# Where the own rows' first layer norm gets its weight and bias: VectorE behind the memory attention, or GpSimd behind the last prefix state

## The chip, the cores and the metric

The kernel runs on one Trainium2 chip, on 8 of its cores at once, which run the same program on other data. A time is the device time of the slowest core, in microseconds (us). A core has TensorE (PE, the matrix engine), VectorE (DVE), ScalarE (ACT), GpSimd (POOL) and SyncE (SP), which here only issues transfers. Each engine runs its own list of instructions in order and waits on semaphores that the others raise.

## The reference, cut to what matters

One decoding step of a hybrid layer for a prompt of 512 rows and 8 samples of 8 rows, in float32. Of it:

```
x    = layer_norm(x, ln0_w, ln0_b)
proj = x @ w_in                            # sq, sk, sv, hq, hf, hi, hg, mq and three branch gates
sw   = window attention; hg = gated linear recurrence (states of 128x128, 4 heads); mx = attention over 256 memory rows
mix  = sum of sigmoid(gate_k) * (branch_k @ w_up_k)
h    = layer_norm(ALPHA * x + mix @ w_o, ln1_w, ln1_b)
y    = layer_norm(ALPHA * h + (silu(h @ w_gate) * (h @ w_up)) @ w_out, ln2_w, ln2_b)
```

The normed x is needed twice: transposed, for the projections, and as rows, for `ALPHA * x`. The change is about the rows.

## The kernel before

Each core computes 72 own rows (64 of the prompt, 8 of one sample) through the whole layer, and of the up to 448 prompt rows before its own the parts that its recurrence and window need ("prev", "pre_..."). A matmul in float32 is made of three passes over high and low halves (`three`, lines 556 to 560: weights low times rows high, and so on; the profile's lines 558, 559 and 560).

The weights come as 72 slabs of 128x2048 (1 MB). For each, SP issues the load into a ring of five buffers, later nine (`MORE_FROM` tells from which slab on each further one counts, and a further one waits for the tile that lay there before); ScalarE copies the high half ("split u", line 1092, in the profile line 1057, w_hi), VectorE subtracts it to get the low half ("rest u", line 1354, w_lo, 128x2048), and TensorE multiplies ("mm name i"). There are four buffers for high halves. `LATE_AT` says behind which slab SP also issues the loads of the window bias, caches and masks, sample memory and state.

The order of everything else is written out by hand. `AFTER` lists, behind each slab's matmuls, the steps that follow; `schedule()` (lines 147 to 176) turns it into one list of steps, and each engine runs its part of each step in that order, but for the few steps that `MOVED` sets elsewhere on one engine. Steps that matter here:

- "ev x": the result of projection x leaves PSUM. For hf, ScalarE copies it to rows; "turn hf": TensorE transposes these (line 650), ScalarE applies tanh, VectorE forms the decay F and the keys HK (lines 1413 to 1418).
- "pre_f h", "pre_g h", "pre_k h", "pre_state h": the prefix's forget gate of head h on TensorE (24 matmuls of 448 columns), its decay on VectorE (tiles prev_k at `roww0`), its transposed keys on ScalarE (tiles prev_k_rows, also over `roww0`), and its state.
- "level l" on GpSimd (lines 1001 to 1042) and "pairs l" on TensorE and VectorE: the recurrence inside the own rows.
- "mx_scores", "mx_norm", "mx_probs", "mx_values": memory attention. Its probabilities lie in the same 8 KB, `roww0`, as the rows of layer norm weight and bias (ROWW, ROWB).
- "hg_out", "hg_norm", "turn_hg": the recurrence's output, normed and transposed.
- "ev up_xy": VectorE multiplies a branch by its gate and adds it to the sum (lines 1526 to 1538); "mix i": TensorE transposes the sum (tile gate_rows_sw, line 650), ScalarE and VectorE form its halves. "states": the new states (line 892). "o": the output projection, whose results VectorE adds to `ALPHA * x` (`sums`, line 1281).
- "filler n": `FILLERS[n]` matmuls of the identity with itself (lines 665 to 673).
- "root": a small Sqrt on ScalarE, which loads the table for it.

The own rows are normed without weight and bias early on ("norm own", tile x_rows), which the transposes read; ScalarE applies weight and bias to the transposed copy. For the rows, GpSimd does it in its "level 6" step: it waits for the last prefix state to leave PSUM (line 1012), loads ln0's weight and bias to 72 partitions (lines 1013 and 1014), waits for both, multiplies and adds over 72x1024 (lines 1016 and 1017), and then issues the loads of ln1's (lines 1019 and 1020). "ev o0" on VectorE waits for it (line 1541).

## Time and profile before

| | |
|---|---|
| median of 3 runs | 337.59 us (336.15 to 362.57) |
| the profiled execution | 338.39 us |
| span of its slowest core (7), first to last instruction | 336.6 us |
| spans of its 8 cores | 330.8 to 336.6 us |
| busy: TensorE, VectorE, ScalarE, GpSimd | 312.6, 250.8, 204.3, 42.2 us |
| DMA | 84.05 MB, mean 250 GB/s |

The profile is of one execution. In a timeline row stand the start, the duration, the engine, the line of the kernel, the operation, the tiles as out<-in, the shapes, how many instructions are merged, and in brackets the idle time ahead with the instruction that ended it. A trailing q (DVEq) means the engine's sequencer. TensorE's matmuls overlap: the distance between starts tells more than a duration. PEclk is the granted clock of TensorE as a share of 2.4 GHz.

### The profile page before, as it was taken

The numbers are of one execution on the slowest core, as the hardware profiler recorded it, in microseconds if no ns is written. First come the engines' busy times: TensorE is split into PE (matmuls) and PEld (weight loads), VectorE is DVE, ScalarE is ACT, GpSimd is POOL, SyncE is SP. The second block draws the span as 40 slices with busy tenths as digits, with TensorE's granted clock in tenths as the row PEclk, the third lists the DMA queues.
The fourth block names the chain that finished last, engine by engine and source line by source line (L and its number), as shares of the span: only waits on it lengthen the run. The fifth ranks groups of instructions, "written<-read, shape, count | busy, mean of one in ns | idle before, by whom it ended". The sixth has DMA issues, their size and how long they took to land.

```text
span 336.6 us, 4434 instructions; the slowest of 8 cores (330.8 to 336.6 us)
## 1 busy us (share of the span) xinstructions
PE 312.6 (93%) x1686; PEld 225.5 (67%) x1686; DVE 250.8 (74%) x277; ACT 204.3 (61%) x262; POOL 42.2 (13%) x58
## 2 busy tenths in 40 slices
PE   8668989998999999999999998989899999999991
PEld 3567847967675678778877565668466666666891
DVE  1446878644575764587668799789999999999954
ACT  2435798567965843544776485271879577689600
POOL 3000001100003000424036067010100000000000
PEclk9979999999999999899999999699999999999997
DMA  6999989693423629964799989849899999999401
GB/s 76 271 284 334 345 285 315 186 326 128 133 118 125 251 65 304 350 221 184 248 316 320 286 308 309 226 153 344 270 319 334 354 339 339 349 346 338 152 2 35
DMA packets 15562, 84.05 MB, mean 250 GB/s; under 512 B 1967, under 2 KB 3613, under 8 KB 6836
## 3 DMA queue, kind: packets, MB, share of 16 engines
q1 hardware_dynamic: 14356, 81.05, 73.3%
q0 software_dynamic: 1040, 2.64, 2.9%
q8 instruction: 14, 0.23, 0.3%
q10 hardware_dynamic: 144, 0.07, 0.1%
q14 instruction: 8, 0.07, 0.1%
HBM read 82.72 MB, written 1.15 MB: 249 GB/s over the span
## 4 chain that ended last, share of the span: by engine, by line
PE 71%; DVE 9%; DMA 7%; ACT 6%; SPq 4%; issue 2%; DVEq 0%; ACTq 0%
PE bank L558 20%; PE bank L559 20%; PE bank L560 20%; DMA w_raw<-in_weights 7%; DVE w_lo L1354 5%; SPq L939 3%; ACT w_hi L1057 2%; PE bank L650 1%; PE bank L862 1%; PE bank L892 1%; SPq L935 1%; PE bank L671 1%; ACT prev_x L1111 1%; PE bank L750 1%; ACT own_x L1111 1%
## 5 line engine op out<-in xcount | busy, mean ns | idle before, releaser
L1354 DVE TENSOR_TENSOR w_lo<-w_raw,w_hi 128x2048 fp32r<-128x2048 f32 (+2 forms) x78 | 168.5, 2183 | 43.2 <-ACT w_hi L1057 42.3
L1057 ACT ACTIVATE w_hi<-w_raw 128x2048 fp32r<-128x2048 f32 (+2 forms) x78 | 137.0, 1780 | 28.4 <-DMA w_raw<-in_weights 15.0
L558 PE MATMUL bank<-w_hi,own_lo 128*72 128x512 f32 (+1 forms) x104 | 41.2, 396 | 2.1 <-DVE w_lo L1354 1.1
L560 PE MATMUL bank<-w_hi,own_hi 128*72 128x512 f32 (+1 forms) x104 | 40.4, 388 | 0.0
L559 PE MATMUL bank<-w_lo,own_hi 128*72 128x512 f32 (+1 forms) x104 | 40.3, 387 | 0.0
L558 PE MATMUL bank<-w_hi,h_lo 128*72 128x512 f32 x88 | 35.1, 399 | 1.8 <-issue 1.6
L560 PE MATMUL bank<-w_hi,h_hi 128*72 128x512 f32 x88 | 34.7, 394 | 0.0
L559 PE MATMUL bank<-w_lo,h_hi 128*72 128x512 f32 x88 | 34.6, 394 | 0.0
L558 PEld LDWEIGHTS bank<-w_hi,own_lo 128*72 128x72 f32 x104 | 14.9, 143 | 10.5 <-issue 1.9
L558 PE MATMUL bank<-w_hi,hidden_lo 128*72 128x256 f32 (+1 forms) x66 | 21.0, 318 | 0.0
L560 PE MATMUL bank<-w_hi,hidden_hi 128*72 128x256 f32 (+1 forms) x66 | 21.0, 318 | 0.0
L559 PE MATMUL bank<-w_lo,hidden_hi 128*72 128x256 f32 (+1 forms) x66 | 20.9, 317 | 0.0
L560 PEld LDWEIGHTS bank<-w_hi,own_hi 128*72 128x72 f32 x104 | 14.9, 143 | 8.7
L559 PEld LDWEIGHTS bank<-w_lo,own_hi 128*72 128x72 f32 x104 | 14.9, 143 | 7.4
L558 PEld LDWEIGHTS bank<-w_hi,h_lo 128*72 128x72 f32 x88 | 12.4, 141 | 9.2 <-issue 2.5
L560 PEld LDWEIGHTS bank<-w_hi,h_hi 128*72 128x72 f32 x88 | 12.5, 142 | 7.9
L559 PEld LDWEIGHTS bank<-w_lo,h_hi 128*72 128x72 f32 x88 | 12.5, 142 | 6.8
L558 PE MATMUL bank<-mem_hi,w_lo 128*128 128x256 f32 x32 | 10.1, 315 | 5.4 <-ACT w_hi L1057 2.8
L1177 ACT ACTIVATE silu_rows<-bank 72x256 f32<-72x256 f32 x11 | 4.2, 382 | 14.9 <-PE bank L560 14.9
L558 PE MATMUL bank<-w_hi,prev_lo 128*128 128x512 f32 (+1 forms) x32 | 11.7, 365 | 0.9 <-DVE win_probs L1431 0.9
L1111 ACT ACTIVATE prev_x<-bank,ln_wb 128x128 f32<-128x128 f32 (+1 forms) x32 | 11.6, 441 | 0.8 <-PE bank L686 0.8
L558 PE MATMUL bank<-prev_hi,w_lo 128*128 128x448 f32 x32 | 12.0, 374 | 0.0
(296 smaller groups left out, 566.9 us busy)
## 6 DMA issues: line engine op xcount, KB each, us to landing
w_raw<-in_weights SPq DMA_DIRECT2D x68, 1024.0 KB, 9.1
w_raw<-in_weights SPq DMA_DIRECT2D x6, 512.0 KB, 15.6
prev_rows<-in_x_prev SPq DMA_DIRECT2D x3, 512.0 KB, 16.5
w_raw<-in_weights SPq DMA_DIRECT2D x4, 256.0 KB, 8.1
ln_w_rows<-in_ln_w POOLq DMA_DIRECT2D x3, 288.0 KB, 7.0
ln_b_rows<-in_ln_b POOLq DMA_DIRECT2D x3, 288.0 KB, 11.2
mem_raw<-in_mem_T SPq DMA_DIRECT2D x4, 128.0 KB, 7.7
mem_raw<-in_mem_T SPq DMA_DIRECT2D x2, 256.0 KB, 8.5
```

Source lines behind the costliest of these rows:

```text
L558: pe.matmul(out, al, bh, start=start, stop=False, skip_group_check=True)
L559: pe.matmul(out, ah, bl, start=False, stop=False, skip_group_check=True)
L560: return pe.matmul(out, ah, bh, start=False, stop=stop, skip_group_check=True)
L650: mm = pe.transpose(bank[:, n * h:n * h + n], src[0:n, P * h:P * h + P], IDENT[0:n, 0:n])
L671: pe.matmul(bank[:, 0:P], IDENT[:], IDENT[:], start=True, stop=True)
L750: mm = pe.matmul(bank[:, 0:P], PKT[h % 2][:, t, :], VP[t][:, cols], start=(t == 0), stop=(t == len(PREV) - 1))
L862: mm = pe.matmul(bank[0:T, T * h:T * h + T], ek[:, h, :], eq[:, h, :], start=True, stop=True, skip_group_check=True)
L939: sp.dma_start(raw[:, n * p:n * p + n], a["weights"][u][:, n * p:n * p + n]).then_inc(event, 16)
L1057: return act.activation(dst, src, ACT.Copy)
L1111: ins = act.activation(x[:, k, :], bank_of(name)[:, n * k:n * k + n], ACT.Identity, bias=LN0[:, KT + 4 * i + k:KT + 4 * i + k + 1], scale= ...
L1177: act.activation(SG[i % 2][:], bank_of(name)[0:T, 0:256], ACT.Tanh, scale=0.5).then_inc(S["silu"], 1)
L1354: dve.tensor_tensor(WL[SLOT[u]][:, k, :], RAW[SLOT[u]][:, k, :], f32(WH[HI[u]][:, k, :]), ALU.subtract).then_inc(w_lo, 1)
```

## The change

VectorE gets a step "x0_rows" that waits for the rows of ln0's weight and bias and does the two passes over x_rows. It stands behind "turn hf". The two loads are issued by GpSimd in its "mx_values" step, once TensorE has finished the memory attention's values and the place is free. GpSimd's "level 6" keeps the multiplications of the recurrence and the wait for the last prefix state, and issues the loads of ln1 there. ScalarE's first "pre_k", which writes into the same place, waits for x0_rows; "ev o0" no longer does. The loads of ln0 and ln1 stay on GpSimd's queue.

With it the written order changes in many places: "turn hf" comes ahead of "pre_f 0", which goes behind gate_sw1's first half; "pairs 0" goes ahead of gate_sw1's second half; "pre_state 2", "pairs 5", "pairs 6" and "pre_state 3" go behind one more up projection each; "ev kv" goes ahead of "split 9" on ScalarE; "hg_norm" goes behind "rest 32" on VectorE; "root 1" goes ahead of the hg gates; "ev o0" goes behind "rest 39". The second of the four further buffers counts from slab 21 on instead of 20, so that slab 20 takes the buffer of slab 7, free after "pre_v 3", and slab 21 the one that waits for "mx_values". The window bias is loaded behind slab 12 instead of 9, the state behind slab 10 instead of 12. Filler 1 has no matmuls any more.

```diff
--- before.py
+++ after.py
@@ -64,43 +64,44 @@
 
 
 
-MORE_FROM = [12, 20, 22, 34]
+MORE_FROM = [12, 21, 22, 34]
 WARM_UP = 5
 PREV_AFTER = {1: [0], 2: [1], 4: [2, 3]}
-LATE_AT = [9, 9, 8, 12]
-FILLERS = [0, 6, 15, 6]
+LATE_AT = [12, 9, 8, 10]
+FILLERS = [0, 0, 15, 6]
 OWN_AFTER = 0
 
 
 AFTER = {
-    "memK": [[("stats", "own"), ("inv", 4, 5), ("std", 4, 5), ("stats", 0), ("norm", "own")], [("ev", "memK"),
+    "memK": [[("std", 4, 5), ("stats", "own"), ("inv", 4, 5), ("norm", "own")], [("ev", "memK"), ("stats", 0),
               ("stats", 1)]],
     "memV": [[("filler", 3), ("inv", 0, 2), ("std", 0, 2), ("xT", "own")], []],
-    "sq": [[("norm", 0)], [("ev", "memV"), ("stats", 2), ("ev", "sq")]],
-    "hi": [[("xT", 0), ("stats", 3)], [("turn", "sq"), ("norm", 1)]],
-    "kv": [[("ev", "kv"), ("ev", "hi"), ("kv_prev",), ("pre_v", 0), ("inv", 2, 4), ("norm", 2), ("std", 2, 4),
-            ("turn", "kv")]],
+    "sq": [[("norm", 0)], [("ev", "memV"), ("ev", "sq")]],
+    "hi": [[("stats", 2), ("xT", 0), ("ev", "kv")], [("turn", "sq"), ("norm", 1)]],
+    "kv": [[("stats", 3), ("kv_prev",), ("ev", "hi"), ("pre_v", 0), ("inv", 2, 4), ("std", 2, 4),
+            ("turn", "kv"), ("norm", 2)]],
     "hq": [[("xT", 1), ("ev", "hq"), ("sw_scores",)], [("xT", 2), ("pre_v", 1)]],
-    "mq": [[("ev", "mq"), ("norm", 3), ("turn", "hq"), ("sw_norm",)], [("pre_v", 2), ("turn", "mq"),
+    "mq": [[("norm", 3), ("ev", "mq"), ("turn", "hq"), ("sw_norm",)], [("pre_v", 2), ("turn", "mq"),
             ("sw_probs",), ("xT", 3)]],
-    "hg": [[("mx_scores",), ("sw_values",)], [("pre_v", 3), ("mx_norm",)]],
-    "gate_sw0": [[("ev", "hg"), ("mx_probs",)], [("ev", "gate_sw0"), ("mx_values",)]],
-    "hf": [[("ev", "hf"), ("filler", 0)], [("pre_f", 0), ("turn", "hf")]],
-    "gate_sw1": [[("pre_g", 0), ("ev", "gate_sw1")], [("pairs", 0), ("pre_f", 1), ("pre_g", 1), ("level", 0),
-                  ("level", 1)]],
-    "gate_mx0": [[("pre_k", 0), ("pairs", 1)], [("pre_f", 2), ("pairs", 2), ("pre_g", 2), ("pre_k", 1)]],
-    "gate_mx1": [[("ev", "gate_mx0")], [("level", 2), ("pre_f", 3), ("level", 3), ("pre_state", 0),
-                  ("ev", "gate_mx1"), ("pre_k", 2)]],
-    "up_sw0": [[("pre_g", 3), ("pre_state", 1), ("pairs", 3), ("root", 0), ("pre_k", 3), ("ev", "up_sw0"),
-                ("pairs", 4), ("pre_state", 2)]],
-    "up_sw1": [[("level", 4), ("pairs", 5), ("level", 5)]],
-    "up_mx0": [[("ev", "up_sw1"), ("pre_state", 3), ("level", 6), ("ev", "up_mx0"), ("pairs", 6)]],
-    "up_mx1": [[]],
+    "hg": [[("mx_scores",), ("sw_values",)], [("mx_norm",), ("pre_v", 3)]],
+    "gate_sw0": [[("mx_probs",)], [("ev", "gate_sw0"), ("filler", 0), ("ev", "hg"), ("mx_values",)]],
+    "hf": [[], [("ev", "hf"), ("turn", "hf"), ("x0_rows",)]],
+    "gate_sw1": [[("pre_f", 0), ("pre_g", 0), ("pairs", 0)], [("pre_f", 1), ("level", 0), ("pre_g", 1),
+                  ("ev", "gate_sw1")]],
+    "gate_mx0": [[("pre_k", 0), ("pairs", 1)], [("pre_f", 2), ("pairs", 2), ("pre_g", 2), ("pre_k", 1),
+                  ("level", 1), ("level", 2)]],
+    "gate_mx1": [[], [("level", 3), ("ev", "gate_mx0"), ("ev", "gate_mx1"), ("pre_f", 3), ("pre_state", 0),
+                  ("pre_k", 2)]],
+    "up_sw0": [[("pre_g", 3), ("pre_state", 1), ("pairs", 3), ("pre_k", 3), ("ev", "up_sw0"), ("pairs", 4),
+                ("root", 0)]],
+    "up_sw1": [[("level", 4), ("level", 5)]],
+    "up_mx0": [[("pre_state", 2), ("pairs", 5), ("ev", "up_sw1"), ("level", 6), ("ev", "up_mx0")]],
+    "up_mx1": [[("pairs", 6), ("pre_state", 3)]],
     "gate_hg0": [[("ev", "up_mx1"), ("hg_out",), ("turn_keys",), ("hg_norm",)], []],
-    "gate_hg1": [[("turn_hg",)], [("ev", "gate_hg0")]],
-    "up_hg0": [[("filler", 1), ("root", 1), ("ev", "gate_hg1"), ("ev", "up_hg0")]],
+    "gate_hg1": [[("turn_hg",)], [("ev", "gate_hg1"), ("root", 1), ("ev", "gate_hg0")]],
+    "up_hg0": [[("filler", 1), ("ev", "up_hg0")]],
     "up_hg1": [[("mix", 0), ("ev", "up_hg1"), ("states",)]],
-    "o": [[("mix", 1), ("new_states",)], [("ev", "o0")], [("ev", "o1")], [("ev", "o2"), ("filler", 2),
+    "o": [[("mix", 1), ("new_states",)], [], [("ev", "o0"), ("ev", "o1")], [("ev", "o2"), ("filler", 2),
            ("ln1",), ("rest", 40), ("ln1_end",)]],
     "ff0": [[], [("ev", "ff0")]],
     "ff1": [[], [("ev", "ff1"), ("hid", 0)]],
@@ -185,16 +186,16 @@
         ("ev", "gate_hg1"): ("split", 35),
         ("hid", 10): ("root", 2),
         ("split", 27): ("pre_f", 3),
-        ("hid", 2): ("rest", 49),
         ("turn_hg",): ("split", 34),
         ("split", 28): ("pre_k", 3),
+        ("hid", 2): ("mm", "ff4", 0),
+        ("ev", "gate_hg0"): ("rest", 35),
     },
     "dve": {
         ("rest", 63): ("ev", "ff10"),
         ("hid", 8): ("rest", 63),
-        ("pre_g", 0): ("split", 21),
         ("rest", 13): ("norm", 3),
-        ("rest", 71): ("ev", "out1"),
+        ("hg_norm",): ("rest", 32),
     },
     "pool": {},
 }
@@ -992,6 +993,11 @@
                     pool.wait_ge(S["xT_lo"], 2 + 2 * len(PREV))
                     for i, x in enumerate((XPH, XPL)):
                         pool.tensor_copy(XPT[:, :, n * i:n * i + n], x[:, :, t0:t0 + n]).then_inc(S["tail"], 1)
+                elif what == "mx_values":
+
+                    full(pool, "mx_values")
+                    load("rows0_in", ROWW[0:T, :], a["ln0_w"].unsqueeze(0).to_broadcast([T, D]))
+                    load("rows0_in", ROWB[0:T, :], a["ln0_b"].unsqueeze(0).to_broadcast([T, D]))
                 elif what == "pre_f" and rest[0] == 0:
                     pool.memset(AS[:], 0.0).then_inc(S["pairs_zero"], 1)
                     for x in EQ + EK:
@@ -1010,12 +1016,6 @@
                         pool.tensor_tensor(HQ[:], HQ[:], F[:], ALU.mult).then_inc(S["fr_done"], 1)
                         pool.tensor_tensor(R[:], R[:], HK[:], ALU.mult).then_inc(S["kd_done"], 1)
                         freed(pool, "pre_state_3")
-                        load("rows0_in", ROWW[0:T, :], a["ln0_w"].unsqueeze(0).to_broadcast([T, D]))
-                        load("rows0_in", ROWB[0:T, :], a["ln0_b"].unsqueeze(0).to_broadcast([T, D]))
-                        pool.wait_ge(S["rows0_in"], 32)
-                        step(pool.tensor_tensor(XN[:], XN[:], ROWW[0:T, :], ALU.mult))
-                        pool.tensor_tensor(XN[:], XN[:], ROWB[0:T, :], ALU.add).then_inc(S["x0_rows"], 1)
-                        pool.wait_ge(S["x0_rows"], 1)
                         load("rows1_in", ROWW[0:T, :], a["ln1_w"].unsqueeze(0).to_broadcast([T, D]))
                         load("rows1_in", ROWB[0:T, :], a["ln1_b"].unsqueeze(0).to_broadcast([T, D]))
                         continue
@@ -1128,6 +1128,8 @@
                 elif what == "pre_k":
 
                     h = rest[0]
+                    if h == 0:
+                        act.wait_ge(S["x0_rows"], 1)
                     full(act, f"pre_k_{h}")
                     if h >= 2:
                         full(act, f"pre_state_{h - 2}")
@@ -1410,6 +1412,10 @@
                     dve.scalar_tensor_tensor(out=KD[h % 2][:, NPREV:512], in0=f[:, t0:NPREV], scalar=1.0,
                                              in1=c[:, 7 + t0:7 + NPREV], op0=ALU.subtract, op1=ALU.mult)\
                         .then_inc(S["pre_k_done"], 1)
+                elif what == "x0_rows":
+                    dve.wait_ge(S["rows0_in"], 32)
+                    step(dve.tensor_tensor(XN[:], XN[:], ROWW[0:T, :], ALU.mult))
+                    dve.tensor_tensor(XN[:], XN[:], ROWB[0:T, :], ALU.add).then_inc(S["x0_rows"], 1)
                 elif what == "turn" and rest[0] == "hf":
                     freed(dve, "turn_hf")
                     for h in range(4):
@@ -1537,8 +1543,6 @@
                         if br == 2:
                             dve.engine_nop().then_inc(S["mix_done"], 1)
                     elif name in ("o0", "o1", "o2"):
-                        if name == "o0":
-                            dve.wait_ge(S["x0_rows"], 1)
                         sums(name, bank_of(name), XN, T, 5, int(name[1]))
                         if name == "o2":
                             dve.wait_ge(S["rows1_in"], 32)
```

## Rows read from the trace of the kernel before

**Rows 1.** The profile page: the span, and the chain of work that ended last

```profile
span 336.6 us, 4434 instructions; the slowest of 8 cores (330.8 to 336.6 us)
...
PE 71%; DVE 9%; DMA 7%; ACT 6%; SPq 4%; issue 2%; DVEq 0%; ACTq 0%
```

**Rows 2.** Span and mean granted TensorE clock of each core: core 4

```profile
core 4: 335.9 us, clock 0.973
```

**Rows 3.** Timeline of TensorE, slowest core (7), 204 to 220 us

```profile
204.45 1.06 PE L671 MATMUL bank<-ident 128*128 128x128 f32 x8
...
205.71 0.47 PE L558 MATMUL bank<-w_hi,branch_lo_hg 128*72 128x512 f32 x1
...
208.31 0.40 PE L560 MATMUL bank<-w_hi,branch_hi_hg 128*72 128x512 f32 x1
210.73 0.47 PE L650 MATMUL bank<-ident,gate_rows_sw 72*128 72x72 f32 x4 [2.02 <-DVEq L1538]
...
219.24 0.41 PE L650 MATMUL bank<-ident,gate_rows_sw 72*128 72x72 f32 x4
```

**Rows 4.** Timeline of VectorE, core 7, 196 to 211 us

```profile
196.00 4.48 DVE L1354 TENSOR_TENSOR w_lo<-w_raw,w_hi 128x2048 fp32r<-128x2048 f32 x2
...
200.90 8.40 DVE L1354 TENSOR_TENSOR w_lo<-w_raw,w_hi 128x2048 fp32r<-128x2048 f32 x2
209.22 0.67 DVE L1532 SCALAR_TENSOR_TENSOR gate_rows_hg<-gate_rows_hg,bank 72x512 f32<-72x512 f32 x1
209.93 0.69 DVE L1536 TENSOR_TENSOR gate_rows_sw<-gate_rows_sw,gate_rows_hg 72x512 f32<-72x512 f32 x1
```

**Rows 5.** Timeline of GpSimd, core 7

```profile
135.00 0.57 POOL L1035 TENSOR_TENSOR decayed_q<-hg_q,decay_in 128x144 f32<-128x144 f32 x1 [28.97 <-DVE hg_k L1418]
...
196.21 6.54 POOL L1016 TENSOR_TENSOR x_rows<-x_rows,ln_w_rows 72x1024 f32<-72x1024 f32 x1 [11.93 <-DMA ln_b_rows<-in_ln_b]
202.83 4.32 POOL L1017 TENSOR_TENSOR x_rows<-x_rows,ln_b_rows 72x1024 f32<-72x1024 f32 x1
```

**Rows 6.** Timeline of GpSimd, core 5

```profile
191.25 2.41 POOL L1016 TENSOR_TENSOR x_rows<-x_rows,ln_w_rows 72x1024 f32<-72x1024 f32 x1 [11.05 <-DMA ln_b_rows<-in_ln_b]
```

**Rows 7.** Timeline of TensorE, core 4, 200 to 218 us

```profile
200.28 0.43 PE L558 MATMUL bank<-w_hi,own_lo 128*72 128x512 f32 x1 [0.96 <-DVE w_lo L1354]
...
210.39 0.47 PE L650 MATMUL bank<-ident,gate_rows_sw 72*128 72x72 f32 x4 [0.24 <-DVEq L1538]
...
217.67 0.41 PE L650 MATMUL bank<-ident,gate_rows_sw 72*128 72x72 f32 x4
```

**Rows 8.** Timeline of TensorE, core 5, 206 to 213 us

```profile
206.65 0.47 PE L650 MATMUL bank<-ident,gate_rows_sw 72*128 72x72 f32 x4 [0.24 <-DVEq L1538]
...
212.33 0.42 PE L650 MATMUL bank<-ident,gate_rows_sw 72*128 72x72 f32 x4
```

**Rows 9.** Busy us by window, core 7: length, PE, PEld, DVE, ACT, POOL, PEclk, DMA, GB/s

```profile
211.00:220.00 9.00, 8.66 (x36) 5.91 (x33) 5.97 (x5) 2.52 (x3) 0.00 (x0) 0.62 0.74 195
```

**Rows 10.** Timeline of TensorE, core 7, around the step hf

```profile
122.01 0.44 PE L558 MATMUL bank<-w_hi,own_lo 128*72 128x512 f32 x1
...
127.59 0.37 PE L558 MATMUL bank<-prev_hi,w_lo 128*128 128x448 f32 x1
...
132.55 0.47 PE L650 MATMUL bank<-ident,proj_rows 72*128 72x72 f32 x4
```

**Rows 11.** Timeline of ScalarE, core 7, around the step hf

```profile
127.79 0.60 ACT L1057 ACTIVATE proj_rows<-bank 72x512 f32<-72x512 f32 x1 [3.38 <-PE bank L560]
```

**Rows 12.** Timeline of VectorE, core 7, around the step hf

```profile
131.19 2.29 DVE L1354 TENSOR_TENSOR w_lo<-w_raw,w_hi 128x2048 fp32r<-128x2048 f32 x1 [4.45 <-ACT w_hi L1057]
```

**Rows 13.** DMA times to landing: bias load of 175 to 225 us

```profile
DMA to landing us min/median/max: 11.2/11.8/12.4
```

**Rows 14.** DMA times to landing: all weight slabs

```profile
DMA to landing us min/median/max: 4.7/9.2/24.5
```

**Rows 15.** Busy time by window, core 7, feed-forward stage

```profile
240.00:320.00 80.00, 79.99 (x388) 51.63 (x387) 77.84 (x66) 62.31 (x55) 0.00 (x0) 1.00 0.93 317
```

## The prediction, made before the changed kernel was run

> **What bounds the kernel now.** The page comes first. The span of the slowest core is 336.6 us, and 71% of the chain that ended last is TensorE [rows 1]. In the feed-forward stage the windows view shows TensorE busy for 79.99 of 80 us at full clock [rows 15]: nothing can be won there, and nothing there can absorb a delay. So whatever moves the start of that stage moves the end of the kernel by as much, and the question is what the change does to TensorE's own timeline between 120 and 240 us.
>
> That timeline, read second, has one hole that the change aims at. After the last matmul of up_hg1 (start 208.31) TensorE waits 2.02 us for VectorE before the transposes of mix 0 at 210.73 [rows 3]. VectorE's timeline says why: two passes that form the low halves of weight slabs (w_lo, 128x2048) take 4.48 us together at 196.00, but 8.40 us at 200.90 [rows 4]. GpSimd's timeline lies beside it: the two passes over x_rows run from 196.21 to 207.15 [rows 5], and its multiplication takes 6.54 us there and 2.41 us on core 5, where it came ahead of VectorE's passes [rows 5, 6]. The two engines hold each other up. After the hole TensorE's clock is granted at 0.62 of full over 211 to 220 us [rows 9], a mixture of its levels of 1.2 and 2.4 GHz.
>
> The other cores are read third, since the time is that of the slowest. Core 4 ends at 335.9 us [rows 2], only 0.7 us ahead of core 7. There the same collision shows as two smaller waits, 0.96 and 0.24 us [rows 7].
>
> **The change part by part.** All times below are core 7's, from the profiled execution: 338.39 us, which is 1.8 us more than its span, and 0.8 us above the median of 337.59 us.
>
> *The collision goes.* GpSimd's two passes leave this stretch and nothing else runs there on GpSimd. VectorE's two passes at 200.90 then cost 4.48 instead of 8.40 us, and end at 205.4 instead of 209.3. Behind them come 0.67 and 0.69 us [rows 4], so the sum of the branches is ready at 206.8. TensorE will want it at 207.3 (208.54, the end of the last up_hg1 matmul's slot, less the filler below). The wait disappears, with 0.5 us to spare: -2.0 us on core 7, -1.2 us (0.96 + 0.24) on core 4. What is late next is the start of o 0, which needs the low half of mix 0 behind one more w_lo pass; that ends about 209.5, when TensorE has just finished the 16 small matmuls of "states".
>
> *Filler 1 goes.* Its six matmuls on the identity hold TensorE from 204.45 to 205.71: -1.26 us [rows 3]. They had cover only while TensorE waited for VectorE anyway; with the wait gone they would have been pure cost, with the wait kept their removal would be worth nothing. So 0 to -1.26, and -1.26 is taken, as it goes with the first term.
>
> *The clock behind the hole.* From the transposes of mix 0 to those of mix 1 TensorE does the same work on each core: 8.51 us on core 7 (210.73 to 219.24, [rows 3]), 7.28 on core 4 (210.39 to 217.67, [rows 7]), 5.68 on core 5 (206.65 to 212.33, [rows 8]). Core 7's waited 2.02 us ahead of it; cores 4 and 5 both waited 0.24 us, and only one of them slowed. So without the wait the stretch can cost 5.68 or 7.28: -2.8 or -1.2 us on core 7, -1.6 or 0 on core 4. The full clock is taken as a little likelier, as there is then no wait on TensorE from turn_hg to mix 0.
>
> *The moved passes on VectorE.* Two tensor_tensor passes of 72x1024: between 0.69 us for 512 columns and 2.24 for 2048 [rows 4], about 1.2 us each, 2.4 together. VectorE stands idle here for 4.45 us ahead of 131.19 [rows 12]. Taken at 0. Behind them on VectorE stand the w_lo pass of slab 21 and the decay steps of head 0; the first reader is TensorE's gate_mx0. Without cover the cost is 2.4 us.
>
> *The new wait for the bias rows.* GpSimd now issues both loads when the memory attention's values are done, near 122.3. Two loads in the old place landed 11.2 to 12.4 us after issue [rows 13], so by about 135; VectorE is ready for them near 130.7. It then stands for up to 4 us, and slab 21 is ready by 140. TensorE needs it at 144.7: from 128.5 come two transposing and pair steps of some 0.8 us, two own half-chunks of 2.79 us (24 matmuls from 122.01 to 127.59) and two prefix steps of 4.96 (127.59 to 132.55) [rows 10]. Taken at 0; the other end is in the rivals.
>
> *The hf transposes move ahead of the prefix step.* Before, pre_f 0 covered ScalarE's copy of hf. Now TensorE has nothing between the last hf matmul (127.59) and the transposes, which need that copy: it starts at 127.79 and takes 0.60 us [rows 10, 11]. TensorE stands until 128.45: +0.9 us. This is the one new stall that can be read off with certainty.
>
> *The rest of the order.* Slab 20 takes the buffer that pre_v 3 frees, so its load starts some 10 us earlier, and 21 takes the late one: the order on SP's queue stays, and slab 20 was not waited for by TensorE. ScalarE's ev kv moves ahead of split 9 and delays it by about 5 us, but pre_v 0 (some 5.5 us on TensorE) stands between it and hq 0, which reads that slab. The window bias is loaded behind slab 12 instead of 9, over 10 us ahead of the window scores that read it. The Sqrt table step (root 1) ahead of the gates lets ScalarE load a table again behind them, in its idle time ahead of ln1. VectorE's rest 32 ahead of hg_norm delays that by one w_lo pass, which TensorE's two half-chunks of gate_hg just cover. ev o0 behind rest 39 leaves VectorE's total the same. Each is taken at 0; together they could be -1 to +2 us, since some margins are under 1 us. The loads of the ln1 rows go out at once behind the last prefix state, where those of ln0 stood.
>
> *A rule beside these rows.* GpSimd's x_rows pass takes 6.54 us beside VectorE's w_lo passes and 2.41 us ahead of them [rows 5, 6]. The Trainium skill, "SBUF — State Buffer", section "Who interferes with whom", says that a VectorE instruction with two SBUF inputs and a GpSimd instruction that reads SBUF exclude each other, each for the whole length of the other; the trace agrees. The rule speaks against the new place as well: the moved passes have two SBUF inputs, and GpSimd's level 0 and 1 steps now run near 131 to 136 us. An estimate by that page: four instructions of VectorE (two w_lo, two x_rows), each held by one of GpSimd's of 0.57 us [rows 5], are 2.3 us, so that slab 21 is ready by 142.3 instead of 140; the sum stays, and the point of rival 4 moves from 17.5 to some 15 us after issue.
>
> *The sum.* Core 7: -2.0 - 1.26 - 2.8 + 0.9 = -5.2, 331.4 us; with the short slow stretch of core 4 kept, 333.0. Core 4: -1.2 - 1.26 - 1.6 + 0.9 = -3.2, 332.7; with its slow stretch kept, 334.3. The slowest core is then at 332.7 us; 1.8 us around the span and 0.8 us from the profiled run to the median give 333.7 us, 1.2% less than 337.59. The other cores ended earlier before and win at least as much as core 4.
>
> **The rivals.**
> 1. *The clock still falls on the slowest core.* The small matmuls of "states" remain, and core 4 slowed after a wait of only 0.24 us; core 5 with the same wait did not. Time: 334.3 + 1.0 = 335.3 us.
> 2. *Another VectorE wait takes the place of the old one.* The margins at mix 0 (0.5 us) and at hg_norm are thin, and VectorE stays nearly full from 196 to 240 us. Then only the filler is won and hf's 0.9 is paid: 336.6 - 1.26 + 0.9 = 336.2, about 337.2 us.
> 3. *More than forecast.* All cores keep the full clock, and core 4 loses its lag, so that core 7's 331.4 or less sets the end: with a little from earlier slabs 330.5 us. Against it speaks that core 4 gains no more than 3.2 us by its own rows.
> 4. *Slower: the bias rows land late.* VectorE stops at x0_rows, and behind it the w_lo of slab 21, which gate_mx0 reads at 144.7. It needs 2.4 + 2.2 us after the landing, so a landing after 140, 17.5 us after issue, is the point from which it costs. The rows say 12.4 at most for such a load [rows 13], but a weight slab once took 24.5 [rows 14]; then landing at 146.8 holds TensorE for 6.8 us, and a fall of the clock like core 7's adds 2.8: 331.4 + 9.6 = 341.0, about 342 us.
> That the change does not do what it says is left without a chance: the wait of o0 for the two passes is gone from the code, and ScalarE's prefix keys, 10 us behind them, wait in its place.
>
> **How the numbers follow.** Forecast 0.43, rival 1 0.27, rival 2 0.13, rival 3 0.12, rival 4 0.05. The range of 330.5 to 338.0 us holds all but rival 4 and the ends of the others. Faster by over 2% means under 330.8 us, slower means over 344.3; about 2% is what a measurement of this kernel can tell from no change. Faster 0.12 (rival 3), within 2% 0.85, slower 0.03 (the far end of rival 4).
>
> **What would show it.** Right: the two w_lo passes ahead of the hg gates take about 4.5 us, no idle time of TensorE ahead of mix 0, mix 0 to mix 1 in 5.7 us, a new idle time of 0.9 us ahead of hf's transposes, x_rows passes of about 1.2 us on VectorE near 133 us, first feed-forward matmul 3 to 5 us earlier, the stage behind it as long as before. Wrong: TensorE waiting for w_lo ahead of gate_mx0, a wait for VectorE at mix 0 or at hg's transposes, or the feed-forward stage stretched by waits for slabs.

## The result, and the profile of the changed kernel

Four runs each, in turns on one chip: 332.4 us median for the changed kernel, 337.8 for the kernel before, a ratio of 0.987 with a 95% interval of 0.984 to 0.990. (One run of the kernel before, at 362.6 us, was slow and counts in the median but not in the ratio, which is therefore not the quotient of the medians.) That is 1.3% less time, within the 2% that were to be told apart. Measured again later, beside other runs, the ratio was 0.983 (0.980 to 0.986). The forecast of 333.7 us was 1.3 us too high. The profiled execution took 332.4 us.

The page and the view of the cores, against [rows 1, 2]: the span fell from 336.6 to 330.6 us, and the chain of work is TensorE's to 77 instead of 71%.

```profile
span 330.6 us, 4409 instructions; the slowest of 8 cores (326.9 to 330.6 us)
...
PE 77%; DMA 7%; SPq 6%; ACT 4%; DVE 4%; issue 2%; DVEq 0%; ACTq 0%
```

```profile
core 4: 330.6 us, clock 0.987
...
core 7: 330.6 us, clock 0.987
```

TensorE's timeline on core 7, where [rows 3] had the hole. The transposes of mix 0 start 2.9 us earlier, with no idle time ahead of them, and those of mix 1 follow in 5.35 us instead of 8.51 (5.7 forecast).

```profile
207.82 0.42 PE L651 MATMUL bank<-ident,gate_rows_sw 72*128 72x72 f32 x4
...
213.17 0.42 PE L651 MATMUL bank<-ident,gate_rows_sw 72*128 72x72 f32 x4
```

VectorE's timeline there, against [rows 4]: the pair of w_lo passes takes 4.49 us, as forecast, where it took 8.40, and the sum of the branches (second row) is done at 206.82, one microsecond before TensorE takes it at 207.82.

```profile
201.01 4.49 DVE L1356 TENSOR_TENSOR w_lo<-w_raw,w_hi 128x2048 fp32r<-128x2048 f32 x2
...
206.13 0.69 DVE L1542 TENSOR_TENSOR gate_rows_sw<-gate_rows_sw,gate_rows_hg 72x512 f32<-72x512 f32 x1
```

One more wait went away with the earlier sum. In the kernel before, TensorE also waited ahead of o 0, just behind mix 0, on five of the eight cores. TensorE and VectorE on core 4 of the kernel before:

```profile
213.29 0.42 PE L558 MATMUL bank<-w_hi,mix_lo 128*72 128x512 f32 x1 [0.26 <-ACT w_hi L1057]
```

```profile
212.53 0.45 DVE L1330 SCALAR_TENSOR_TENSOR mix_lo<-bank,mix_hi 128x288 fp32r<-128x288 f32 x1
```

The profile names ScalarE's w_hi, but that pass belongs to slab 37, and o 0 reads slab 35. What o 0 does read is the low half of mix 0 (mix_lo), and on each of the five cores it starts 0.31 us behind the end of that. In the changed kernel mix_lo is done 0.8 us ahead of o 0, and no core waits there.

GpSimd's timeline, against [rows 5]: from the issue of a load at 186.92 to 217.19 us it does nothing.

```profile
186.92 0.53 POOL L972 DMA_DIRECT2D ln_b_rows<-in_ln_b  x1
217.19 0.82 POOL L972 DMA_DIRECT2D out_state_p<-state_prev  x1 [29.74 <-DVEq L1493]
```

Two windows of core 7, columns as in [rows 9]: the 9 us behind mix 0 have the full clock (1.00 instead of 0.62), and the feed-forward window of [rows 15] is as full as it was.

```profile
208.10:217.10 9.00, 7.86 (x46) 5.46 (x44) 7.98 (x15) 5.68 (x5) 0.00 (x0) 1.00 0.89 281
240.00:320.00 80.00, 80.00 (x415) 54.18 (x414) 76.14 (x65) 56.43 (x51) 0.00 (x0) 1.00 0.86 296
```

The early part shows the two prices. First TensorE at hf, core 7, against [rows 10]: the transposes now wait for ScalarE's copy. From start to start it is 1.07 us, where two matmuls in a row are 0.23 apart, so the new stall is some 0.85 us (0.9 forecast).

```profile
127.68 0.39 PE L561 MATMUL bank<-w_hi,own_hi 128*72 128x512 f32 x1
128.75 0.47 PE L651 MATMUL bank<-ident,proj_rows 72*128 72x72 f32 x4 [0.68 <-ACT proj_rows L1057]
```

Then VectorE on core 4, against [rows 12], and the DMA view of what was issued there from 122 to 124 us (KB each, median us to landing). The passes take 1.22 us each here, but the rows landed 15.8 us after issue, where core 7's had landed after at most 12.4 in the old place [rows 13], and VectorE stood for 8.0 us instead of the 4 that were forecast. On the other cores it stood for 0.9 to 5.7. Over the eight cores the load of the bias rows took 10.9 to 13.3 us in the old place and 10.3 to 15.8 in the new one.

```profile
130.72 0.31 DVE L1424 TENSOR_SCALAR hg_k<-decay_in 128x288 f32<-128x288 f32 x1
139.04 1.22 DVE L1417 TENSOR_TENSOR x_rows<-x_rows,ln_w_rows 72x1024 f32<-72x1024 f32 x1 [8.02 <-DMA ln_b_rows<-in_ln_b]
140.30 1.22 DVE L1418 TENSOR_TENSOR x_rows<-x_rows,ln_b_rows 72x1024 f32<-72x1024 f32 x1
141.44 2.28 DVE L1356 TENSOR_TENSOR w_lo<-w_raw,w_hi 128x2048 fp32r<-128x2048 f32 x1
```

```profile
w_raw<-in_weights SPq DMA_DIRECT2D x4, 1024.0 KB, 15.4
ln_w_rows<-in_ln_w POOLq DMA_DIRECT2D x1, 288.0 KB, 10.6
ln_b_rows<-in_ln_b POOLq DMA_DIRECT2D x1, 288.0 KB, 15.8
```

Slab 21's low half was then ready at 143.72; TensorE starts gate_mx0 at 144.96, without a wait. The margin was 1.2 us, not 5.

One stall was not forecast at all. TensorE and VectorE on core 4, ahead of hg_out:

```profile
188.31 0.40 PE L561 MATMUL bank<-w_hi,own_hi 128*72 128x512 f32 x1
189.22 0.41 PE L882 MATMUL bank<-hg_v_rows,pairs 72*72 72x128 f32 x2 [0.51 <-issue]
```

```profile
185.68 2.29 DVE L1356 TENSOR_TENSOR w_lo<-w_raw,w_hi 128x2048 fp32r<-128x2048 f32 x1
187.89 0.49 DVE L1479 COPY_PREDICATED pairs<-level_masks,bank 72x288 f32<-72x288 int32 x1
```

The profile calls the 0.51 us "issue". But VectorE's masked copy of the last pairs ends at 188.38, 0.07 us after TensorE's last matmul started, and hg_out reads it. In the order before, this copy stood ahead of the w_lo pass. Why TensorE starts only 0.84 us behind the end of the copy is not shown.

**Core 4, stretch by stretch.** Lengths between the starts of TensorE's steps in its timelines, us:

| stretch | before | after | difference | forecast |
|---|---|---|---|---|
| start to mx_values | 118.37 | 118.82 | +0.45 | 0 |
| mx_values to up_sw | 50.83 | 50.35 | -0.48 | +0.9 |
| up_sw to hg_out | 19.55 | 20.05 | +0.50 | 0 |
| turn_hg to mix 0 | 11.48 | 8.61 | -2.87 | -2.46 |
| mix 0 to first feed-forward matmul | 21.78 | 19.87 | -1.91 | -1.6 |
| from there to the end | 103.74 | 102.73 | -1.01 | 0 |

The differences make -5.3 us (hg_out to turn_hg, left out here, takes 10.2 us in both), the -3.2 us of the forecast are its last column. Three of them are not the change's: the start to mx_values takes from 113.5 to 118.8 us over the cores of either trace, core 4's clock was granted at half for 3.4 us near 122 us in the execution before and not in the one after (this is worth about 1.5 us: over two profiles of the changed kernel this stretch takes 50.2 to 50.4 us on the eight cores without such a fall and 51.7 to 51.8 on the eight with one), and at 0.81 for 9 us of the feed-forward stage, also before only (1.0 us).

### The profile page after: what moved, and what is told of

Same layout as the page of the kernel before. It is cut to its first block, busy times and chain, and to the rows that moved or that the text cites. A ratio compares the mean times of both kernels' runs of the same rounds, so it can differ in the third digit from the quotient of the medians.

```text
span 330.6 us, 4409 instructions; the slowest of 8 cores (326.9 to 330.6 us)
## 1 busy us (share of the span) xinstructions
PE 306.7 (93%) x1674; PEld 221.9 (67%) x1674; DVE 249.1 (75%) x279; ACT 204.4 (62%) x262; POOL 32.3 (10%) x56
## 4 chain that ended last, share of the span: by engine, by line
PE 77%; DMA 7%; SPq 6%; ACT 4%; DVE 4%; issue 2%; DVEq 0%; ACTq 0%
PE bank L559 22%; PE bank L561 22%; PE bank L560 22%; DMA w_raw<-in_weights 7%; SPq L940 4%; ACT w_hi L1057 2%; DVE w_lo L1356 1%; PE bank L863 1%; PE bank L751 1%; PE bank L651 1%; SPq L948 1%; PE bank L672 1%; ACT prev_x L1111 1%; SPq L936 1%; PE bank L893 1%
## 5 line engine op out<-in xcount | busy, mean ns | idle before, releaser
L1356 DVE TENSOR_TENSOR w_lo<-w_raw,w_hi 128x2048 fp32r<-128x2048 f32 (+2 forms) x78 | 164.6, 2130 | 40.4 <-ACT w_hi L1057 39.4
L559 PEld LDWEIGHTS bank<-w_hi,h_lo 128*72 128x72 f32 x88 | 12.4, 141 | 9.2 <-issue 2.5
L559 PEld LDWEIGHTS bank<-mem_hi,w_lo 128*128 128x128 f32 x32 | 7.5, 233 | 7.9 <-ACT w_hi L1057 4.1
## 6 DMA issues: line engine op xcount, KB each, us to landing
ln_w_rows<-in_ln_w POOLq DMA_DIRECT2D x3, 288.0 KB, 10.2
ln_b_rows<-in_ln_b POOLq DMA_DIRECT2D x3, 288.0 KB, 12.6
```

The costliest lines, as they stand in the source:

```text
L559: pe.matmul(out, al, bh, start=start, stop=False, skip_group_check=True)
L1356: dve.tensor_tensor(WL[SLOT[u]][:, k, :], RAW[SLOT[u]][:, k, :], f32(WH[HI[u]][:, k, :]), ALU.subtract).then_inc(w_lo, 1)
```

## The experiments

Each was timed against the kernel before, and the ratio stands with its interval. For the small terms the lengths of TensorE's stretches are read from the traces, on cores whose clock did not fall there. In the first four runs (E1, E2, E3 and E7) the granted clock was at 0.81, between its two levels, for some 45 to 75 us of the feed-forward stage (the kernel before took 348.9 us beside them), so only ratios and earlier stretches are read from them.

**E1: the passes back on GpSimd, all else as changed.**

```
-    "hf": [[], [("ev", "hf"), ("turn", "hf"), ("x0_rows",)]],
+    "hf": [[], [("ev", "hf"), ("turn", "hf")]],
...
                         freed(pool, "pre_state_3")
+                        load("rows0_in", ROWW[0:T, :], ...)
+                        load("rows0_in", ROWB[0:T, :], ...)
+                        pool.wait_ge(S["rows0_in"], 32)
+                        step(pool.tensor_tensor(XN[:], XN[:], ROWW[0:T, :], ALU.mult))
+                        pool.tensor_tensor(XN[:], XN[:], ROWB[0:T, :], ALU.add)
```

> The changed kernel with only the two x_rows passes and their loads put back where they were: on GpSimd, behind the last prefix state; the order of everything else stays the changed one. Theory (the collision of GpSimd's passes with VectorE's w_lo passes is what held TensorE ahead of mix 0, and the new order does not remove it): on most cores TensorE waits 1 to 2 us for VectorE ahead of mix 0, the stretch mix 0 to mix 1 takes 6.5 to 8.5 us on some, one of GpSimd's two passes takes over 4 us, time 335.0 us (333.8 to 337). Rival (the rest of the new order alone removes the wait): no wait of TensorE ahead of mix 0, 332.0 to 333.0 us.

Measured: ratio 1.006 (1.002 to 1.011), slower than the kernel before. up_hg to mix 0 took 8.6 us on all eight cores, and the clock fell to half behind it on all eight. GpSimd, VectorE and TensorE on core 7:

```profile
197.50 4.40 POOL L1017 TENSOR_TENSOR x_rows<-x_rows,ln_w_rows 72x1024 f32<-72x1024 f32 x1 [10.88 <-DMA ln_b_rows<-in_ln_b]
201.97 4.34 POOL L1018 TENSOR_TENSOR x_rows<-x_rows,ln_b_rows 72x1024 f32<-72x1024 f32 x1
```

```profile
197.35 2.28 DVE L1355 TENSOR_TENSOR w_lo<-w_raw,w_hi 128x2048 fp32r<-128x2048 f32 x1
199.55 0.45 DVE L1329 TENSOR_TENSOR branch_lo_hg<-bank,branch_hi_hg 128x288 fp32r<-128x288 f32 x1
200.04 8.43 DVE L1355 TENSOR_TENSOR w_lo<-w_raw,w_hi 128x2048 fp32r<-128x2048 f32 x2
```

```profile
209.90 0.74 PE L651 MATMUL bank<-ident,gate_rows_sw 72*128 72x72 f32 x4 [2.79 <-DVEq L1539]
```

The theory holds: the passes in that place make the wait, and the new order alone loses. The rows can be read as strict turns. Take 2.35 and 2.41 us for GpSimd's passes and 2.25 for a w_lo pass when nothing else runs (E7, below). The first x_rows pass waits for the w_lo pass of 197.35 to end at 199.63 and is done at 201.98 (the row: 201.90); the next w_lo pass runs to 204.2, the second x_rows pass to 206.6 (206.31), the last w_lo pass to 208.9 (208.47). The Trainium skill says so, in "SBUF — State Buffer", section "Who interferes with whom": an instruction of VectorE with two SBUF inputs and one of GpSimd that reads SBUF keep each other out for their whole length. The trace agrees, to 0.4 us over the four passes.

**E2: the passes on VectorE, and nothing else of the change.**

```
-    "hf": [[("ev", "hf"), ("filler", 0)], [("pre_f", 0), ("turn", "hf")]],
+    "hf": [[("ev", "hf"), ("filler", 0)], [("pre_f", 0), ("turn", "hf"), ("x0_rows",)]],
```

> The kernel before with only the two x_rows passes moved to VectorE behind the turning of hf, with the loads behind the memory attention's values; its order of steps, fillers and buffers of before stays. Theory (the moved passes alone remove the wait and the fall of the clock; the rest of the order gives the 1.26 us of the filler and costs 0.9 us at hf and 0.5 us ahead of hg_out): no wait ahead of mix 0, up_hg to mix 0 in 6.8 us (5.58 of the changed kernel plus the filler), mix 0 to mix 1 in 5.7 us, no idle time of TensorE at hf's transposes, time 333.0 us (332 to 334.5). Rival (the new order makes most of the gain): over 335.5 us.

Measured: ratio 0.990 (0.986 to 0.993). up_hg to mix 0 took 6.87 us on the six cores at full clock and mix 0 to the first feed-forward matmul 19.88; no core's clock fell to half there. The move alone makes 1.0% of the changed kernel's 1.3 to 1.7%, so most of the gain.

**E3: filler 1 back.** `FILLERS = [0, 6, 15, 6]` in the changed kernel.

> The changed kernel with filler 1 back (6 matmuls on the identity ahead of up_hg0). Theory (without a wait at mix 0 the filler is pure cost): TensorE's work from up_hg to mix 0 grows from 5.58 to 6.84 us on every core, time 333.6 us (333.2 to 334.1). Rival (VectorE is so close behind at mix 0 or at o that the filler fills a wait that is there anyway): 332.4 us, within 0.3.

Measured: ratio 0.992 (0.988 to 0.996), beside which no run of the changed kernel stood on that chip. up_hg to mix 0 took 6.87 us on six cores, 1.29 more than 5.58, with nothing given back. The filler is pure cost once the wait is gone; by the ratio alone this would not be shown.

**E7: the kernel before without filler 1.** `FILLERS = [0, 0, 15, 6]` in the kernel before.

> The kernel before without filler 1. Theory (the filler had cover as long as TensorE waited for VectorE at mix 0): the wait ahead of mix 0 grows by as much as the filler leaves, from 2.0 to about 3.3 us on core 7 and from 1.2 to about 2.4 us on core 4, and the time stays at 337.6 us (336.9 to 338.3). Rival (the filler was pure cost in the kernel before too): 336.3 us, the wait as long as before.

Measured: ratio 1.003 (0.999 to 1.007). On five cores up_hg to mix 0 took 9.06 to 9.09 us, as with the filler (9.06 on core 7), and the idle time ahead of mix 0 was 2.8 us instead of 2.0 [rows 3], with 0.4 us more ahead of the second half of up_hg; behind it the clock fell for 10 us instead of 3 to 7. Here the filler was covered. Whether it also kept part of the clock is not shown: in E1, without it as well, the clock fell for 3 to 10 us. On cores 6 and 7 the stretch took 5.6 and 5.5 us, and core 7 shows why: GpSimd's passes were over before VectorE's pair began.

```profile
192.58 2.35 POOL L1016 TENSOR_TENSOR x_rows<-x_rows,ln_w_rows 72x1024 f32<-72x1024 f32 x1 [6.77 <-DMA ln_b_rows<-in_ln_b]
195.00 2.41 POOL L1017 TENSOR_TENSOR x_rows<-x_rows,ln_b_rows 72x1024 f32<-72x1024 f32 x1
```

```profile
202.78 4.49 DVE L1354 TENSOR_TENSOR w_lo<-w_raw,w_hi 128x2048 fp32r<-128x2048 f32 x2
```

**The changed kernel again**, beside E4 to E6.

> The changed kernel once more, as the measure for the runs beside it. Both theories: 0.987 of the time before (0.984 to 0.990), up_hg to mix 0 in 5.6 us on every core, no fall of the clock to half behind mix 0.

Measured: ratio 0.983 (0.980 to 0.986), up_hg to mix 0 in 5.57 or 5.58 us on every core, no fall behind it.

**E4: hf's turning behind pre_f 0 again.**

```
-    "hf": [[], [("ev", "hf"), ("turn", "hf"), ("x0_rows",)]],
-    "gate_sw1": [[("pre_f", 0), ("pre_g", 0), ("pairs", 0)], [("pre_f", 1), ...
+    "hf": [[], [("ev", "hf"), ("pre_f", 0), ("turn", "hf"), ("x0_rows",)]],
+    "gate_sw1": [[("pre_g", 0)], [("pairs", 0), ("pre_f", 1), ...
```

> The changed kernel with the turning of hf back behind the prefix step pre_f 0, and pairs 0 back behind the second half of gate_sw1. Theory (the copy of hf by ScalarE is hidden again by pre_f 0, and nothing else was won by the earlier turn): no idle time ahead of hf's transposes, the way from the last hf matmul to gate_mx0 0.8 to 0.9 us shorter, time 0.8 us less than the changed kernel's. Rival (the early turn is what gives GpSimd's level 0 its time): TensorE waits ahead of pairs 0, and the time is the changed kernel's or more.

Measured: ratio 0.982 (0.978 to 0.985). mx_values to up_sw took 49.15 to 49.21 us on four cores instead of 50.21 (49.70 on core 4, which waited 0.25 us for a w_lo pass), with no idle time of TensorE ahead of pairs 0. The early turn costs 1.0 us, and all that it buys by these rows is margin: on core 4 half of the 1.0 us was lost again at that wait. In the whole time that can't be told from the changed kernel's.

**E5: the rows loaded later.** The two loads go from behind mx_values to behind GpSimd's level 0.

> The changed kernel with the loads of the ln0 rows issued by GpSimd behind its level 0 (near 133 us) instead of at once behind the memory attention's values (near 123 us). Theory (rival 4 of the prediction: VectorE stands at the two passes until the rows have landed, and slab 21's low half stands behind it): the rows land 12 to 16 us after issue, near 147, VectorE stands over 12 us, TensorE waits 4 to 8 us ahead of gate_mx0 (which it reaches near 145), and the time is 4 to 10 us over the changed kernel's. Rival (the 16 us were the burst of slab loads that starts at 122.5 us, and a load behind it lands in 5 us): landing near 139, no wait of TensorE, the changed kernel's time.

Measured: ratio 1.009 (1.006 to 1.012), so 8.8 us over the changed kernel's time on the same chip. The bias rows landed 7.5 to 12.6 us after issue over the cores, sooner than the 12 to 16 expected. VectorE stood for 10.8 to 15.9 us; VectorE and TensorE on core 7:

```profile
145.69 1.22 DVE L1416 TENSOR_TENSOR x_rows<-x_rows,ln_w_rows 72x1024 f32<-72x1024 f32 x1 [15.92 <-DMA ln_b_rows<-in_ln_b]
...
148.09 2.28 DVE L1355 TENSOR_TENSOR w_lo<-w_raw,w_hi 128x2048 fp32r<-128x2048 f32 x1
```

```profile
150.47 0.67 PE L559 MATMUL bank<-w_hi,own_lo 128*72 128x512 f32 x1 [6.60 <-issue]
```

TensorE starts 0.10 us after the w_lo pass ends; it waited 1.5 to 6.6 us over the cores, and its clock then fell to half for 3 to 7 us on seven of them. So rival 4 of the prediction was a real mechanism, with about the price given for it, and the changed kernel lies 1.2 us from its edge on core 4.

**E6: the rows loaded by SyncE, just ahead of slab 21.**

```
+                    if u == 21:
+                        sp.dma_start(ROWW[0:T, :], ...).then_inc(S["rows0_in"], 16)
+                        sp.dma_start(ROWB[0:T, :], ...).then_inc(S["rows0_in"], 16)
```

> The changed kernel with the loads of the ln0 rows issued by SyncE on its own queue just ahead of slab 21, instead of by GpSimd. Theory (in GpSimd's queue the rows share the DMA engines with the burst of slabs 21 to 25, which takes 25 us; ahead of them in one queue they do not): they land within 5 us of issue, VectorE no longer stands at the two passes for over 1 us, slab 21's low half is ready 5 to 8 us earlier, and the time is the changed kernel's within 0.3%, since that wait was hidden. Rival (such a load takes 12 us by itself, in any queue): landing 11 us or more after issue, VectorE stands as before.

Measured: ratio 0.986 (0.982 to 0.990), every stretch as long as in the changed kernel. VectorE no longer stands on any core; on core 7 the rows were there 8.1 us after the issue at 122.9 or sooner (the trace has no landing for them):

```profile
130.82 0.31 DVE L1422 TENSOR_SCALAR hg_k<-decay_in 128x288 f32<-128x288 f32 x1
131.04 1.21 DVE L1415 TENSOR_TENSOR x_rows<-x_rows,ln_w_rows 72x1024 f32<-72x1024 f32 x1
...
134.14 2.29 DVE L1354 TENSOR_TENSOR w_lo<-w_raw,w_hi 128x2048 fp32r<-128x2048 f32 x1 [0.37 <-ACT w_hi L1055]
```

VectorE's standing was hidden, as the equal stretches show (334.0 us can't be told from the changed kernel's 333.0 beside it), and it goes with the queue. Whether the late landing came from GpSimd's queue as such or from standing beside the slabs, this run doesn't part, as it changed both. VectorE's own work was not what held the rows up at the end: in the changed kernel on core 4 it was idle for the last 8.0 us before they landed.

**E8: the passes on GpSimd, but early.** They stand behind GpSimd's level 1, and VectorE's prefix keys of head 0 wait for them.

> The changed kernel with its early loads, but the two x_rows passes on GpSimd, behind its level 1 (where it stands for 13 us for want of work), and VectorE's prefix keys of head 0 behind them. Theory (what was won is the place, not the engine: no GpSimd pass beside the w_lo passes ahead of mix 0): up_hg to mix 0 in 5.6 us, no wait ahead of mix 0, the changed kernel's time within 0.4% (0.983 to 0.990 of before). Rival (the engine matters: GpSimd's passes collide with VectorE's w_lo pass of slab 21 and its prefix steps here as they did there, and hold gate_mx0 or the prefix keys): GpSimd's passes take over 5 us together, TensorE waits 1 us or more between 140 and 150 us, the time 2 us or more over the changed kernel's.

Measured: ratio 0.987 (0.982 to 0.992); up_hg to mix 0 in 5.58 us, no new wait of TensorE. The rival was right about the collision and wrong about its price: the passes took 5.6 us, and VectorE's scan beside them 3.18 instead of 1.09, all in time that nobody needed. GpSimd and VectorE on core 7:

```profile
137.73 2.54 POOL L1045 TENSOR_TENSOR x_rows<-x_rows,ln_w_rows 72x1024 f32<-72x1024 f32 x1
140.35 3.07 POOL L1046 TENSOR_TENSOR x_rows<-x_rows,ln_b_rows 72x1024 f32<-72x1024 f32 x1
```

```profile
138.05 3.18 DVE L1409 TENSOR_TENSOR_SCAN prev_decay<-prev_f,zero 128x448 f32<-128x448 f32 x1
```

The stretch from mx_values to the end took 211.5 to 211.8 us on cores without a fall of the clock, as in the changed kernel. So it is the place that won, not the engine.

**E9: pairs 6 where it stood before.**

```
-    "up_mx0": [[..., ("level", 6), ("ev", "up_mx0")]],
-    "up_mx1": [[("pairs", 6), ("pre_state", 3)]],
+    "up_mx0": [[..., ("level", 6), ("ev", "up_mx0"), ("pairs", 6)]],
+    "up_mx1": [[("pre_state", 3)]],
```

> The changed kernel with pairs 6 back at the end of up_mx0's list, as it stood before (pre_state 3 stays behind up_mx1). Theory (the 0.5 us of TensorE ahead of hg_out are VectorE's masked copy of pairs 6, which the new order put behind a w_lo pass): the copy runs one w_lo pass earlier, the gap of 0.91 us from start to start ahead of hg_out becomes 0.23, time 0.5 to 0.7 us less than the changed kernel's, and 27.5 us from hg_out back to up_sw stay otherwise. Rival (it is the time TensorE takes for the nine waits written ahead of hg_out): the gap stays 0.9 us.

Measured: ratio 0.983 (0.979 to 0.987). up_mx to hg_out took 11.20 us instead of 11.68 to 11.92, and the gap ahead of hg_out on core 4 closed to 0.24, with the same waits written ahead of it:

```profile
188.29 0.40 PE L561 MATMUL bank<-w_hi,own_hi 128*72 128x512 f32 x1
188.53 0.38 PE L882 MATMUL bank<-hg_v_rows,pairs 72*72 72x128 f32 x2
```

**E10: E4, E6 and E9 together.**

> The changed kernel with the three edits together: hf's turning behind pre_f 0, the ln0 rows loaded by SyncE ahead of slab 21, pairs 6 earlier. Theory (each removes a wait of its own, and they lie in different stretches): 1.0 us from hf and 0.6 us from hg_out, so 1.6 us less than the changed kernel, 0.978 of before (0.975 to 0.982); from mx_values to the end 210.0 us on a core without a fall of the clock, instead of 211.6. Rival (VectorE is the common limit, and what is saved at hf comes back as a wait for a w_lo pass further on): 0.982 to 0.987, and a new wait of TensorE ahead of mix 0 or o.

Measured: ratio 0.982 (0.978 to 0.986), 331.4 us. mx_values to the end took 209.9 to 210.1 us on cores without a fall, 1.6 less than the 211.5 to 211.9 of the changed kernel; the savings add up, and no new wait came. It is the fastest by median, but its interval overlaps the changed kernel's: 1.6 us less is shown for the stretch, not for the whole time.

**E11: the kernel before with the move and without filler 1.** E2 with `FILLERS = [0, 0, 15, 6]`.

> The kernel before with two edits only: the x_rows passes on VectorE behind the turning of hf (with the early loads), and filler 1 left out. Nothing else of the new order. Theory (these two edits carry the whole gain, and the rest of the order only costs: 1.0 us at hf, 0.6 us ahead of hg_out): no wait ahead of mix 0, up_hg to mix 0 in 5.6 us, from mx_values to the end 210.0 to 210.4 us on a core without a fall of the clock (211.5 to 211.8 in the changed kernel), 0.982 of before (0.978 to 0.986), so no slower than the changed kernel. Rival (the new order is needed so that VectorE is in time at mix 0 once the filler is gone): a wait of 0.3 us or more ahead of mix 0, 211.5 us or more from mx_values to the end, 0.987 or more.

Measured: ratio 0.989 (0.984 to 0.994), in the rival's range, with an interval that reaches into the theory's. The wait ahead of mix 0 that the rival named did not come. By the stretches each had half. up_hg to mix 0 took 5.58 us without a wait on every core, and 210.3 and 210.5 us from mx_values to the end on two of them. The others lost it again in two places. On five cores TensorE waited 0.4 to 1.2 us ahead of gate_mx0; VectorE and TensorE on core 1:

```profile
137.76 1.33 DVE L1417 TENSOR_TENSOR x_rows<-x_rows,ln_b_rows 72x1024 f32<-72x1024 f32 x1
...
139.81 1.34 DVE L1405 TENSOR_TENSOR_SCAN prev_decay<-prev_f,zero 128x448 f32<-128x448 f32 x1
...
142.29 4.48 DVE L1355 TENSOR_TENSOR w_lo<-w_raw,w_hi 128x2048 fp32r<-128x2048 f32 x2
```

```profile
144.66 0.43 PE L558 MATMUL bank<-w_hi,own_lo 128*72 128x512 f32 x1 [1.18 <-issue]
```

That is rival 4 in small: the bias rows had landed after 10.2 to 14.1 us over the cores, and in the old order VectorE does the prefix steps of head 0 (139.05 to 142.3) ahead of slab 21's w_lo pass, which the changed order puts right behind the x_rows passes. And ahead of o 0 TensorE waited 0.19 us on every core; ScalarE, VectorE and TensorE on core 0:

```profile
201.22 1.28 ACT L1241 ACT_TABLE_LOAD   x1
...
202.63 1.90 ACT L1056 ACTIVATE w_hi<-w_raw 128x2048 fp32r<-128x2048 f32 x1
```

```profile
204.56 2.29 DVE L1355 TENSOR_TENSOR w_lo<-w_raw,w_hi 128x2048 fp32r<-128x2048 f32 x1 [0.19 <-ACT w_hi L1056]
206.77 0.45 DVE L1331 SCALAR_TENSOR_TENSOR mix_lo<-bank,mix_hi 128x288 fp32r<-128x288 f32 x1
```

```profile
207.53 0.43 PE L558 MATMUL bank<-w_hi,mix_lo 128*72 128x512 f32 x1 [0.19 <-ACT w_hi L1056]
```

The label names ScalarE again, but o 0 starts 0.31 us behind the end of mix_lo, as in the kernel before. By the rows, ScalarE's second table load puts the w_hi pass of 202.63 late, VectorE's w_lo pass waits 0.19 us for it, and mix_lo stands behind that. Behind the wait the clock fell to half on cores 0, 4 and 6, and not on the other five. In the changed kernel ScalarE does its Sqrt step ahead of the gates, has no second table load here, and this w_lo pass doesn't wait. So the rest of the new order keeps the margin that the two edits need in these two places. By the whole time that is worth about what it costs at hf and hg_out: 0.989 here can't be told from the 0.987 and 0.983 of the changed kernel, so the two edits carry most of the gain.

## Why the prediction came out

The likeliest case came true, by the mechanism that it named, and 1.3 us better than its number. Two terms were mis-sized, two steps were wrong without moving the time much, and part of the 1.3 us is luck with the clock of one core.

- *The collision.* Right in place and mechanism: 4.49 us for the pair, no wait ahead of mix 0, and the low half of mix 0 done at 209.51 on core 7, with "about 209.5" forecast. On core 4 it was mis-sized: 1.2 us of idle time forecast, 1.6 us won from start to start (11.48 to 8.61, less 1.29 for the filler). E1 brings it back on every core, E2 removes it by the move alone, and E8 shows that any early place would do.
- *Filler 1.* Right: -1.26 forecast, 1.29 measured. E3 and E7 show both halves of the reason, pure cost without the wait and cover with it.
- *The clock behind the hole.* The likelier end came true on all cores, and this is the other mis-sized term: core 4 won 1.9 us where 1.6 were allowed, core 7 3.2 (mix 0 to the first feed-forward matmul, 23.0 to 19.86) for 2.8. The forecast's floor of 5.68 us was core 5's, and it held a wait of 0.26 us ahead of o 0 that went too: mix 0 to mix 1 took 5.35. Rival 1 took cores 4 and 5 as having waited 0.24 us only; both had this second wait. Over the ten traces without a wait at mix 0 or ahead of o 0 (all but the kernel before, E1, E7 and E11), none of 80 cores fell there.
- *hf's transposes.* Right, 0.9 forecast, 1.0 by E4.
- *The bias rows.* The outcome (0) was right, the step was not: "about 135" came from core 7's two landings in the old place. On core 4 they took 15.8 us, VectorE stood for twice as long as forecast, and the margin was 1.2 us.
- *The rule at the new place.* The estimate of 2.3 us of holding over four passes there was too high: over the eight cores the two x_rows passes took 2.44 to 2.85 us together, where 2.44 is their time with GpSimd idle, and slab 21's w_lo pass 2.3 as elsewhere.
- *The rest of the order at 0.* Wrong in one step: pairs 6 behind a w_lo pass costs 0.5 to 0.7 us (E9). It stayed inside the -1 to +2 that were given for it, but was not among the margins that were gone through.
- *Core 4 as the slowest.* The forecast took core 4's clock falls at 122 us and in the feed-forward stage as given. They came and went between executions: -1.5 and -1.0, with +0.45 for a later start, are the 2.1 us that core 4 won beyond its forecast, and the other differences nearly cancel. The median, whose slowest core changes from run to run, shows 1.3 us of it. That part is luck. Why a core's clock falls near 120 us in some executions stays open.

## What to carry to other kernels

Move a pass to where both engines that share its cost have nothing due; which engine does it then matters little (E8). A filler is free only as long as the wait behind it lasts, so take both out in one go. When an order is rewritten, go through each engine's queue for what now stands behind a long pass: the two losses here, 1.0 us and 0.5 to 0.7, were both a short step put on the wrong side of a long one, while two moves that seemed to do nothing kept the margin that E11 lacks.

## What the hardware showed that was not expected

- How long TensorE waited at mix 0 and the clock behind it went together. Behind 2.0 us or more of idle time ahead of mix 0 the clock fell to half on 19 of 19 cores (the kernel before, E1, E7); behind 0.19 to 0.54 us ahead of mix 0 or o 0 on 5 of 13 (the kernel before, E7, E11); without a wait at either on none of 80.
- Idle time marked "issue" was a wait for another engine in two places: 0.51 us ahead of hg_out (gone in E9) and 6.60 us ahead of gate_mx0 (E5, ending 0.10 us after VectorE's pass). And a wait marked with ScalarE's w_hi was one for VectorE's mix_lo: on all 16 cores that waited ahead of o 0 (the kernel before, E7, E11) it ended 0.31 us behind mix_lo, and 0.11 to 0.19 us behind the w_hi pass.
- The same 288 KB load, issued by GpSimd just as a burst of slabs starts, landed after 10.3 to 15.8 us over the cores of one execution, and VectorE stood for it from 0.9 to 8.0 us.
